# Attention with undivided probabilities, sums from columns of ones, and two output tiles begun beside the last head

### What does this kernel compute?

```python
def one_block(args):
    q_blk, blk = args
    s = jnp.einsum('bqhd,bkhd->bhqk', q_blk, k, preferred_element_type=jnp.float32) * scale
    query_pos = blk * Q_BLOCK + jnp.arange(Q_BLOCK)
    s = jnp.where(key_pos[None, :] <= query_pos[:, None], s, NEG_INF)
    p = jax.nn.softmax(s, axis=-1).astype(v.dtype)
    return jnp.einsum('bhqk,bkhd->bqhd', p, v)
...
return jnp.concatenate([o_gdn, o_mla], axis=-1) @ w_out
...
x = x + gate1[:, None, :] * y
```

### What does the change do?

The values lie between columns of ones: for each pair of heads 64 columns of one head's values, 64 of ones, 64 of the other's. A head's value product then takes 128 columns of weights and leaves 64 rows of sums of values and 64 rows that all hold the row sum of the exponentials, and each head has a PSUM bank for itself. VectorE no longer divides the probabilities: it takes the reciprocal of the 64 rows of sums (64x512) and multiplies it onto the 64 rows of values, once per head. The exponentials no longer accumulate sums, and the transposes wait for the exponentials. VectorE's order is new: the maxima of head h + 2 follow the taking of head h - 1. TensorE does the first seven of eight matmuls of output tile 0 ahead of the values of head 7, those of tile 1 behind them, and the eighth of both at the start of the projection.

```diff
--- before.py
+++ after.py
@@ -240,7 +240,13 @@
         lrs = place(PREP_AT + 2560, 2, S)
         rk = place(PREP_AT + 1024, 4, S)
         krot = place(PREP_AT + 3584, S)
-        vall = place(PREP_AT + 4096, TT, 8, C)
+        vtok = hT.rearrange("p k s -> p (k s)")[:, 0:TT * 4 * 3 * C].rearrange("p (t q b d) -> p t q b d", t=TT, q=4, b=3)
+        vones = hT.rearrange("p k s -> p (k s)")[:, 0:TT * 4 * 3 * C].rearrange("p (t x) -> p t x", t=TT)
+
+        def values_and_ones(kt, h):
+            at = h // 2 * 3 * C + h % 2 * C
+            return vones[:, kt, at:at + P]
+
         sqq = [place(PREP_AT + 6144 + j * S, S) for j in range(2)]
         qT = [place(KT * S + h * S, S) for h in range(7)] + [place(PREP_AT + 7168, S)]
         uqx = place(PAIR_END, 2, 8, P)
@@ -326,8 +332,8 @@
             sem("q_taken"), sem("kn_taken"))
         k_ln, k_rs, k_ready, rq_ln, rq_exp = (
             sem("k_ln"), sem("k_rs"), sem("k_ready"), sem("rq_ln"), sem("rq_exp"))
-        score_out, max_ready, exp_ready, prob_ready = (
-            sem("score_out"), sem("max_ready"), sem("exp_ready"), sem("prob_ready"))
+        score_out, max_ready, exp_ready = (
+            sem("score_out"), sem("max_ready"), sem("exp_ready"))
         pT_out, pT_ready, o_out, o_ready = sem("pT_out"), sem("pT_ready"), sem("o_out"), sem("o_ready")
         xmix_ready, lora_out, lora_ready = sem("xmix_ready"), sem("lora_out"), sem("lora_ready")
         out_landed = [sem("out0_landed"), sem("out1_landed")]
@@ -364,7 +370,7 @@
         hgains = sb("hgains", [P, 2])
         rqs = sb("rqs", [P, 32])
         rqt = sb("rqt", [P, 32])
-        soft = sb("soft", [P, 2, 4, 4])
+        soft = sb("soft", [P, 2, 2, 4])
         gate_cols = sb("gate_cols", [P, KT])
         one = cc("eps")[:, 3:4]
 
@@ -1073,7 +1079,7 @@
                     m.then_inc(score_out, 1)
 
             def turn_prob(h):
-                pe.wait_ge(prob_ready, h + 1)
+                pe.wait_ge(exp_ready, 3 * h + 3)
                 for kts in ((0,), (1, 3), (2,)):
                     for kt in kts:
                         at = TURN_AT[kt]
@@ -1084,14 +1090,13 @@
                     m.then_inc(pT_out, 1)
 
             def values(h):
-                a, p = h % 2, h // 2
                 pe.wait_ge(pT_ready, 3 * h + 3)
-                if a == 0 and p >= 2:
-                    pe.wait_ge(o_ready, p - 1)
+                if h >= 2:
+                    pe.wait_ge(o_ready, h - 1)
                 if h == 0:
                     pe.wait_ge(rq_ln, 2)
                 for kt in range(TT):
-                    m = mm(PS[a * C:(a + 1) * C, 5 if p % 2 else 2, kt * P:S], vall[:, kt, h],
+                    m = mm(PS[:, 5 if h % 2 else 2, kt * P:S], values_and_ones(kt, h),
                            probT[h % 2][:, turn_at(kt):turn_at(kt) + S - kt * P], kt == 0, kt == TT - 1)
                 m.then_inc(o_out, 1)
 
@@ -1109,9 +1114,6 @@
                     values(h - 1)
                 if h < 6:
                     scores(h + 2)
-            values(7)
-            pe.wait_ge(o_ready, 4)
-
             def tile(j, src, first, last, base, slot, mt, ready, wring):
                 for k in range(KT):
                     if ready is not None:
@@ -1120,6 +1122,20 @@
                            first and k == 0, last and k == KT - 1)
                 return m
 
+            def begun_tile(t, ks):
+
+                for k in ks:
+                    if k >= 4:
+                        pe.wait_ge(o_ready, 2 * (k - 4) + 2)
+                    m = mm(PS[:, t, :], wrings[0][:, 0, k, t * P:(t + 1) * P], mix0[:, k], k == 0, k == KT - 1)
+                return m
+
+            pe.wait_ge(w_landed[0], 16)
+            pe.wait_ge(tile_taken, 2)
+            begun_tile(0, range(KT - 1))
+            values(7)
+            begun_tile(1, range(KT - 1))
+
             def stream(name, src, wring, idx, after):
 
                 b, t0 = BLK[name], TIL[name]
@@ -1128,6 +1144,9 @@
                     pe.wait_ge(w_landed[slot], ((b + c) // 2 + 1) * 16)
                     for mt in range(2):
                         t = 2 * c + mt
+                        if c == 0:
+                            begun_tile(t, range(KT - 1, KT)).then_inc(tile_out, 1)
+                            continue
                         pe.wait_ge(tile_taken, t0 + t + 1)
                         tile(t % 4, src, True, True, 0, slot, mt, None, wring).then_inc(tile_out, 1)
                     mm(PS[0:1, 7, 0:1], ones1[:], ones1[:]).then_inc(w_used, 1)
@@ -1572,6 +1591,7 @@
                 for x, g, r in ((dq[:, 0], 48, 0), (dq[:, 1], 49, 0)):
                     do(stt(x, x, t2T[:, g:g + 1], lrs[:, r], ALU.mult, ALU.mult))
                 do.tell(stt(dkv, dkv, t2T[:, 50:51], lrs[:, 1], ALU.mult, ALU.mult), lat_ready, 1)
+                do(dve.memset(vtok[:, :, :, 1], 1.0))
                 yield
 
             def rotated(h):
@@ -1601,9 +1621,9 @@
             for h in range(5, 8):
                 rotated(h)
 
-            def softmax(h):
-                mx, negm, den, rden = (soft[:, h % 2, j] for j in range(4))
-                pr, col = prob[h % 2], 0
+            def maxima(h):
+                mx, negm = (soft[:, h % 2, j] for j in range(2))
+                col = 0
                 for g, tiles in GROUPS:
                     dve.wait_ge(score_out, 3 * h + g + 1)
                     n = len(tiles)
@@ -1614,34 +1634,26 @@
                     do.tell(stt(negm[:, col:col + n], mx[:, col:col + n], -1.0, rqs[:, h * 4 + col:h * 4 + col + n],
                                 ALU.mult, ALU.mult), max_ready, 3 * h + g + 1)
                     col += n
-                col = 0
-                for g, tiles in GROUPS:
-                    dve.wait_ge(exp_ready, 3 * h + g + 1)
-                    n = len(tiles)
-                    do(dve.reciprocal(rden[:, col:col + n], den[:, col:col + n]))
-                    for k, t in enumerate(tiles):
-                        x = pr[:, prob_at(t):prob_at(t) + (t + 1) * P]
-                        ins = ts(x, x, rden[:, col + k:col + k + 1], None, ALU.mult)
-                        if t == TT - 1:
-                            do.tell(ins, prob_ready, h + 1)
-                        else:
-                            do(ins)
-                    col += n
-
-            def take_values(p):
-                dve.wait_ge(o_out, 2 * p + 2)
-                do.tell(dve.tensor_copy(mix0[:, 4 + p], PS[:, 5 if p % 2 else 2, :]), o_ready, p + 1)
-
-            softmax(0)
-            for h in range(1, 8):
-                softmax(h)
-                if h < 5:
-                    scaled(h + 3)
-                if h == 2:
+
+            def take_values(h):
+                a, b = HALVES[h % 2], 5 if h % 2 else 2
+                dve.wait_ge(o_out, h + 1)
+                do(dve.reciprocal(rs[a, 0], PS[HALVES[1 - h % 2], b, :]))
+                do.tell(tt(mix0[a, 4 + h // 2], PS[a, b, :], rs[a, 0], ALU.mult), o_ready, h + 1)
+
+            maxima(0)
+            maxima(1)
+            scaled(4)
+            for h in range(8):
+                if h:
+                    take_values(h - 1)
+                if h < 6:
+                    maxima(h + 2)
+                if h == 0:
                     row_scales(1)
-                if h >= 3 and h % 2:
-                    take_values((h - 3) // 2)
-            take_values(3)
+                if h < 3:
+                    scaled(h + 5)
+            take_values(7)
 
             def square_sum(idx, k):
 
@@ -2106,7 +2118,8 @@
             def copy_values(tokens):
                 for t in tokens:
                     act.wait_ge(v_out, t + 1)
-                    do.tell(fn(vall[:, t].rearrange("p h d -> p (h d)"), PS[:, 7 - t % 2, :], ACT.Copy), v_copied, t + 1)
+                    do.tell(fn(vtok[:, t, :, 0:3:2], PS[:, 7 - t % 2, :].rearrange("p (q a d) -> p q a d", q=4, a=2), ACT.Copy),
+                            v_copied, t + 1)
 
             def key_scale(h):
                 act.wait_ge(kss_out, h + 1)
@@ -2151,15 +2164,14 @@
             square_heads(1)
 
             def exponentials(h, g):
-                negm, den = soft[:, h % 2, 1], soft[:, h % 2, 2]
+                negm = soft[:, h % 2, 1]
                 tiles = GROUPS[g][1]
                 act.wait_ge(max_ready, 3 * h + g + 1)
                 for t in tiles:
                     col = TILES.index(t)
                     ins = fn(prob[h % 2][:, prob_at(t):prob_at(t) + (t + 1) * P],
                              PS[:, SETS[h % 2][g], SCORE_AT[t]:SCORE_AT[t] + (t + 1) * P], ACT.Exp,
-                             bias=negm[:, col:col + 1], scale=rqs[:, h * 4 + col:h * 4 + col + 1],
-                             accum_out=den[:, col:col + 1])
+                             bias=negm[:, col:col + 1], scale=rqs[:, h * 4 + col:h * 4 + col + 1])
                     if t == tiles[-1]:
                         do.tell(ins, exp_ready, 3 * h + g + 1)
                     else:
```

### What does the profiler show before the change?

The page is one execution under the profiler, slowest core; times in us unless marked ns, Lnnn a source line. Parts: engine busy times, 40 slices in busy tenths (PEclk is TensorE's granted clock), DMA queues, the critical chain, the costliest instruction groups (busy, mean ns, idle before and its releaser), DMA issues.

```text
span 1856.2 us, 42632 instructions
## 1 busy us (share of the span) xinstructions
PE 1737.2 (94%) x18405; PEld 1230.7 (66%) x18405; DVE 1151.5 (62%) x2042; ACT 513.9 (28%) x928; POOL 42.3 (2%) x56
## 2 busy tenths in 40 slices
PE   6988879988999999999999999999879899999998
PEld 2345455454478888888844566666554688888887
DVE  3555474655768788778573566566646675566663
ACT  2533332464032331000113444443321332310001
POOL 0000000100100000000000000000000000000000
PEclk8999989999989999999999999999989899999999
DMA  8211001201735564443302111111204143322331
GB/s 313 81 47 47 25 16 31 91 1 48 227 112 144 174 181 137 134 121 109 86 12 61 40 40 41 40 33 59 93 3 136 46 136 91 91 74 86 91 91 69
DMA packets 212822, 160.57 MB, mean 87 GB/s; under 512 B 13080, under 2 KB 200091, under 8 KB 211484
## 3 DMA queue, kind: packets, MB, share of 16 engines
q1 hardware_dynamic: 201756, 115.91, 21.8%
q0 software_dynamic: 10880, 41.95, 6.7%
HBM read 155.73 MB, written 2.10 MB: 85 GB/s over the span
## 4 chain that ended last, share of the span: by engine, by line
PE 80%; DVE 10%; ACT 5%; DMA 3%; issue 2%; SPq 0%; DVEq 0%; ACTq 0%
PE PS L534 80%; DMA arena<-in_w_mod_dram 2%; DVE arena L1276 1%; ACT arena L2159 1%; DVE arena L1403 1%; ACT hT L1925 1%; ACT arena L2173 1%; DVE arena L1417 0%; DVE arena L1407 0%; ACT arena L2232 0%; DVE rs L1649 0%; DVE arena L1410 0%; ACT rs L1895 0%; DVE arena L1499 0%; DVE soft L1612 0%
## 5 line engine op out<-in xcount | busy, mean ns | idle before, releaser
L534 PE MATMUL PS<-arena 64*64 64x64 f32 (+5 forms) x12520 | 1071.8, 312 | 74.3 <-DVE arena L1417 16.9
L534 PEld LDWEIGHTS PS<-arena 64*64 64x64 f32 (+2 forms) x12520 | 757.8, 148 | 397.6 <-issue 222.3
L534 PE MATMUL PS<-hT,arena 128*128 128x256 f32 (+3 forms) x2480 | 559.0, 480 | 11.4 <-ACT hT L1925 7.3
L534 PEld LDWEIGHTS PS<-hT,arena 128*128 128x128 f32 (+2 forms) x2480 | 352.6, 174 | 148.2 <-issue 94.9
L1706 DVE TENSOR_TENSOR arena<-arena,PS 128x256 f32<-128x256 f32 x280 | 117.8, 421 | 133.7 <-PE PS L534 128.1
L2206 ACT ACTIVATE arena<-arena 128x256 f32<-128x256 f32 x128 | 53.3, 417 | 256.2 <-DVE arena L1706 255.9
L2187 ACT ACTIVATE arena<-PS 128x256 f32<-128x256 f32 x40 | 15.4, 386 | 350.0 <-PE PS L534 350.0
L1276 DVE SCALAR_TENSOR_TENSOR arena<-arena,cond 128x256 f32<-128x256 f32 x192 | 93.1, 485 | 6.9
L1673 DVE TENSOR_TENSOR arena<-arena 128x512 f32<-128x512 f32 x64 | 44.3, 692 | 80.9 <-PE PS L534 79.4
L534 PEld LDWEIGHTS PS<-cst,arena 64*64 64x64 f32 (+2 forms) x2752 | 64.6, 137 | 12.8 <-issue 11.2
L534 PE MATMUL PS<-cst,arena 64*64 64x64 f32 (+2 forms) x2752 | 69.7, 221 | 3.3 <-issue 2.1
(11 more groups left out here) (260 smaller groups left out, 1226.6 us busy)
## 6 DMA issues: line engine op xcount, KB each, us to landing
arena<-in_w_mod_dram POOLq DMA_DIRECT2D x40, 1024.0 KB, 7.5
arena<-in_w_up_dram SPq DMA_DIRECT2D x128, 256.0 KB, 4.5
arena<-in_w_down_dram SPq DMA_DIRECT2D x128, 256.0 KB, 3.6
arena<-in_w_in_dram SPq DMA_DIRECT2D x19, 512.0 KB, 5.0
arena<-in_w_mod_dram SPq DMA_DIRECT2D x8, 1024.0 KB, 16.9
arena<-in_w_out_dram SPq DMA_DIRECT2D x4, 1024.0 KB, 6.8
arena<-in_rwkv_w_r_dram SPq DMA_DIRECT2D x8, 512.0 KB, 4.4
arena<-in_rwkv_w_k_dram SPq DMA_DIRECT2D x8, 512.0 KB, 5.7
```

The lines of the kernel that those rows point to most:

```text
L534: return pe.matmul(o, l, r, start=first, stop=last)
```

### What were the times without the change?

| what | value |
|---|---|
| median of three runs | 1850.87 us |
| the profiled execution, its span | 1857.97 us, 1856.2 us |
| TensorE, VectorE, ScalarE busy in the span | 94%, 62%, 28% |
| first score matmul of head 0 | 383.03 us |
| first matmul of the output projection | 449.58 us |
| last tile of the output projection taken by VectorE | 507.42 us |
| DMA share in 456 to 476 us, in 476 to 500 us | 0.57, 0.91 |

### Did it help?

The kernel needs nearly the same time, 0.38% more.

The changed kernel takes 1860.55 us (median of 16 runs, 1852.12 to 1868.02) and the kernel before 1854.32 us (median of 16, 1845.37 to 1859.68). The ratio is 1.0038, 95% interval 1.0022 to 1.0053: slower by 4 to 10 us, outside the range forecast.

The account below looks back on a forecast made before the run. TensorE was to limit the middle heads and VectorE's modulation chain the end; the first tile's 5 to 6 us plus a microsecond or two from loads made 6.5 us gained: predicted 1844.5 us, range 1837 to 1851.

Parts of the forecast that it names:

- The reciprocal was taken as 0.7 us: VectorE, per head: a reciprocal of 512 elements costs about 0.7 us, hidden, judged from those of one and two elements.
- the 6.3 us that had been forecast: TensorE's time per head: about 7,400 columns streamed, at 14.00 us for 32 records of 512 columns; 51 us for eight.
- 451 had been forecast: First output tile behind the heads: comes at 451 us against 456.6, some 5 to 6 us earlier.
- 6.5 had been counted: Whole kernel: 6.5 us gained, from the earlier first tile plus a microsecond or two if weight loads collide less.
- the rest of the sum: Forecast without the reciprocal's cost: 6.3 us a head, first tile at 451 us, 6.5 us gained in all.
- the microsecond or two from fewer collisions of the loads: Behind the first output tile: a microsecond or two more gained if the loads of the weights collide less.
- TensorE would be the limit of the middle heads: Attention heads: TensorE limits the middle ones, with about 4 us idle in the first two and 1 to 2 before the last.
- two tiles would be complete near 452 us: Out projection: two output tiles complete near 452 us instead of 463.6, 11 us that do not all reach the end.
- the first tile, not the second, moves the end: Behind the heads: VectorE's eight modulation blocks start with the first output tile, so the end moves by its 5 to 6 us.
- The way to the other side: Reciprocal of 4 us or more: VectorE needs nearly 8 us a head, first tile no earlier, 1853 us; slower given 0.08.

### Why was the prediction wrong?

The main cause: the division by row sums became a reciprocal of 64x512 elements that takes 3.36 us per head and stands in VectorE's order ahead of the next maxima. Eight heads, from the first maximum to the last transposes, took 57.7 us against 57.3 before, so the time that the change took out of VectorE and ScalarE came back whole. What was left was the cost of the new order behind the heads: two output tiles begun beside the last head come out together, and the first of them is taken 20.3 us after the last transposes instead of 14.9. About 1.3 us of that is clock: the same order took 19.0 us at a granted clock of 1.00, where the changed kernel had 0.92. The first tile starts VectorE's chain of modulation blocks, which sets the end of this stage: from that tile to the norm's first product it took 57.26 us in both kernels (the chain 1.2 us less than before, the norm behind it 1.2 us more). 0.4 us in the heads and 5.4 us behind them make the lag of 5.8 us; the runs show 1.0038 (1.0022 to 1.0053), 4 to 10 us.

- **The reciprocal was taken as 0.7 us, from those of one and two elements at 164 and 166 ns. This step failed.** It took 3355 ns. With a copy of the same shape (688 ns) in its place, so that the values were multiplied by the sums, a head took the 6.3 us that had been forecast, the first tile was taken at 450.65 us where 451 had been forecast (before it was 456.83, which the prediction gave as 456.6), and the ratio was 0.9959 (0.9936 to 0.9981), about 7.6 us faster than before where 6.5 had been counted. So the rest of the sum was near the mark; only the microsecond or two from fewer collisions of the loads does not show, since from the first tile to the norm's first product that kernel took 57.9 us against 57.3 before. The Trainium skill says on the page "VectorE: DVE Perf Modes", section "First, the fixed hardware budget", that Reciprocal is an iterative divide on the first two of the eight slices (the chained arithmetic units of a lane) with a repeat count of 8. The trace agrees in so far as the reciprocal took nearly five times as long as the copy, 3355 against 688 ns; it shows nothing of slices or repeats, and the page gives no duration.
- **That TensorE would be the limit of the middle heads.** Wrong as built: one loop of two heads took 16.6 us, through the reciprocal, its product with the values, the maxima behind them in VectorE's order, the exponentials, the copies, the scores, the transposes and the values. It is the place as well as the length: with the maxima moved ahead of the division, and the same eight reciprocals of 3.36 us, a head took 6.8 to 7.5 us instead of 8.3 and the ratio was 0.9984 (0.9965 to 1.0003).
- **That two tiles would be complete near 452 us.** They were complete near 463.1 us, hardly earlier than the 463.5 us before, because the heads gained nothing.
- **That the first tile, not the second, moves the end.** Right, and it turned the sign, since two tiles were complete no later than before and the first was taken 5.6 us later: TensorE finished its eight tiles as early as before and then stood 4.86 us for VectorE's blocks. With the values of head 7 put ahead and tile 0 finished before tile 1 begins, and the reciprocals left as they are, the first tile was taken 13.1 us after the last transposes and the ratio was 0.9993 (0.9971 to 1.0015).
- **The way to the other side was named, with a reciprocal of 4 us or more, but priced at 1853 us.** It assumed that the first tile would then come no earlier than before; it came 5.6 us later, since without shorter heads the new order holds it back behind most of the second. The length that was needed was also less than 4 us, because the loop, not VectorE's load alone, set the pace: with the maxima first, where VectorE waited for nobody in the middle heads, a head took 6.8 to 7.5 us, and in the changed kernel 8.3.

The two remedies were run one at a time; what they give together was not run.

### What carries over to other kernels?

Before a small operation is made wide, find its duration at the new size: here the times of one and two elements, 164 and 166 ns, gave no sign of the 3355 ns that 512 took. When an engine's order is changed to let one kind of work run ahead, look at what stands before it in that order: the long operation whose result is needed late goes behind the short one whose result is needed early. And when work is begun early to fill a gap, ask which of its pieces the next stage starts from, and finish that one first.

### What did the runs show of the hardware?

VectorE's reciprocal of float32 took 164 ns for one element and 166 ns for two per partition (128 partitions, SBUF to SBUF), and 3355 ns for 512 per partition (64 partitions, out of PSUM). An estimate from these is (3355 - 166) / 510 = 6.3 ns for each further element, though the step from one to two showed only 2 ns and no run has a size between. That the source was PSUM does not explain it: a copy from the same place in the same shape took 688 ns, and so did the product of the same shape.

At a granted clock of 1.00 TensorE's value product of a head, eight records, took 2.32 us with 128 columns of weights and 2.37 with 64, so the 64 columns of ones were free there.
